# Two-layer transformer trunk on one core: eight products of the first output projection done as split products, in a new order around row tile 0

## The diff under test

Four things are done.

- The products of both halves of row tile 1 over k 0 to 3 (eight plain products) become split products (`mix_split`). For this ACT and DVE split, at the end of the attention loop, the first four blocks of the rows of tile 1 and the pieces 10 and 12 into slots 1 and 2.
- PE's order after the loop is new: 12 products of the split half 0, then the memory heads of tile 0, then the rest of half 0 of tile 1 and so on, with the memory heads of tile 1 last but for some of half 1.
- ACT copies the last unit's result behind the square sum of tile 0, and the third FFN piece (piece 16) is split on ACT and DVE directly before the rows of tile 0, where it stood behind the norm of tile 1.
- For short units ACT copies both banks of turned probabilities, DVE none.

Two semaphores are renamed (`mem_high`, `mem_low` to `early_high`, `early_low`) and counted on.

```diff
+        def out_parts(hf):
+
+            return w_hi[:, 1 + hf, :], w_lo[:, 1 + hf, :]
...
+            def mix_split(hf):
+
+                label = ("mix", 0, 1, hf)
+                begin(label, 2 + hf)
+                pe.wait_ge(early_low, MEM_PARTS + hf + 2)
+                w = [y.rearrange("p (c n) -> p c n", c=4) for y in out_parts(hf)]
+                for k in range(4):
+                    ins = thrice(bank(2 + hf), [y[:, k, P:2 * P] for y in (x_hi, x_lo)], [y[:, k, :] for y in w],
+                                 k == 0, False)
+                ins.then_inc(used, 1)
+                n_used[0] += 1
+                cut0_free[4 + hf] = (used, n_used[0])
...
-            mix_part(0, 1, {0: w[0]}, head_k, 2)
-            weigh_unit(UNITS0[-1])
+            out_free[0], out_free[1] = cut0_free[4], cut0_free[5]
+            mix_split(0)
             pe.wait_ge(*bk.empty(("o", UNITS0[-2][0])))
             mix_part(0, 0, w, memory_k, 0)
+            mix_part(0, 1, {0: w[0]}, head_k[4:], 2)
+            weigh_unit(UNITS0[-1])
+            mix_split(1)
             pe.wait_ge(*bk.empty(("o", UNITS0[-1][0])))
             mix_part(0, 1, {0: w[0]}, memory_k, 2)
-            mix_part(0, 1, {1: w[1]}, range(KD - 1), 2)
+            mix_part(0, 1, {1: w[1]}, range(4, 5), 2)
             turn(FPRE0, "f0T", (4, 5, 6, 7), [0])
-            mix_part(0, 1, {1: w[1]}, [KD - 1], 2)
+            mix_part(0, 1, {1: w[1]}, range(5, KD), 2)
...
             def turned_probs(u, nk):
-                copy(("pT", u, 0), probsT(u)[:, 0, :, 0:nk, :],
-                     bank(4).rearrange("p (h k q) -> p h k q", h=2, k=2)[:, :, 0:nk, :])
+                for b in range(2 if nk == 1 else 1):
+                    copy(("pT", u, b), probsT(u)[:, b, :, 0:nk, :],
+                         bank(4 + b).rearrange("p (h k q) -> p h k q", h=2, k=2)[:, :, 0:nk, :])
...
+                    if s == len(units):
+                        act.wait_ge(*bk.full(("qcT", 0)))
+                        act.activation(x_hi[:, 0:4, P:2 * P], mixT[:, 0:4, P:2 * P], ACT.Copy).then_inc(early_high, 1)
+                        for hf in range(2):
+                            n = OUT_RAW + 2 * hf
+                            act.wait_ge(raw_full[n % RAW], 16 * (n // RAW + 1))
+                            act.wait_ge(*out_free[hf])
+                            act.activation(out_parts(hf)[0], raw[:, n % RAW, :], ACT.Copy).then_inc(early_high, 1)
...
             post_norm(POST0, 0, ("mix", 0), spare)
+            mixed(*(UNITS0[-1][x] for x in (0, 2, 3)))
             pre_norm(FPRE0, 0, 0)
+            cut_high0(2)
             raise_turned("f0T", 0)
             post_norm(POST0, 1, ("mix", 0), spare)
-            cut_high0(2)
             pre_norm(FPRE0, 1, 0)
...
             pre_norm(FPRE0, 0, hres)
+            cut_rest(2, FFN0 + 2, CUT0 + 3)
             lower_turned("f0T", 0)
             post_norm(POST0, 1, ("mix", 0), xn)
-            cut_rest(2, FFN0 + 2, CUT0 + 3)
             pre_norm(FPRE0, 1, hres)
```

More of the change, by code:

```diff
@@ L321, in trunk @@
         sink_in, sink_ok = sem("sink_in"), sem("sink_ok")
-        mem_high, mem_low = sem("mem_high"), sem("mem_low")
+        early_high, early_low = sem("early_high"), sem("early_low")
         soft_a, soft_b, soft_high = sem("soft_a"), sem("soft_b"), sem("soft_high")
@@ L437, in trunk @@
         cut0_free = {}
+        out_free = {}
+        OUT_RAW = 2 + CUT0
+        MEM_PARTS = NT + 1
         cut_free = {}
@@ L573, in memory_part @@
                 if x == 0 and n == 0:
-                    pe.wait_ge(mem_high, NT + 1)
+                    pe.wait_ge(early_high, NT + 1)
                 elif n == 0:
-                    pe.wait_ge(mem_low, tt + 1)
+                    pe.wait_ge(early_low, tt + 1)
                 else:
-                    pe.wait_ge(mem_low, NT + 1)
+                    pe.wait_ge(early_low, NT + 1)
                 for c in range(4):
@@ L718, in mix_part @@
                         ins = pe.matmul(bank(b + hf), mixT[:, k, tt * P:(tt + 1) * P], w[hf].at(k, 0, FB),
-                                        start=(k == 0), stop=(k == KD - 1))
+                                        start=(k == 0), stop=(k == KD - 1), skip_group_check=True)
                     if ks[-1] == KD - 1:
@@ L742, in _ @@
             memory_rows(w, 1, range(4))
-            free_after[1] = (mem_low, NT + 1)
+            free_after[1] = (early_low, NT + 1)
             for tt in range(NT):
@@ L1414, in attend @@
                         cut_high0(1)
-                    if s >= 2:
+                    if 2 <= s <= len(units):
                         mixed(*(units[s - 2][x] for x in (0, 2, 3)))
@@ L1457, in _ @@
                 act.activation(mem_x[0][:, :, tt * P:(tt + 1) * P], memT[:, 4:8, tt * P:(tt + 1) * P], ACT.Copy)\
-                    .then_inc(mem_high, 1)
+                    .then_inc(early_high, 1)
             act.wait_ge(raw_full[1], 16)
-            act.activation(w_hi[:, MEM_SLOT, :], raw[:, 1, :], ACT.Copy).then_inc(mem_high, 1)
+            act.activation(w_hi[:, MEM_SLOT, :], raw[:, 1, :], ACT.Copy).then_inc(early_high, 1)
             def memory_out(tt):
@@ L1862, in turned_probs @@
             def turned_probs(u, nk):
-                copy(("pT", u, 1), probsT(u)[:, 1, :, 0:nk, :],
-                     bank(5).rearrange("p (h k q) -> p h k q", h=2, k=2)[:, :, 0:nk, :])
+                if nk > 1:
+                    copy(("pT", u, 1), probsT(u)[:, 1, :, 0:nk, :],
+                         bank(5).rearrange("p (h k q) -> p h k q", h=2, k=2)[:, :, 0:nk, :])
             def attend(units):
@@ L1877, in attend @@
                         normalise(u, layer, i, (keys[1] - keys[0]) // P)
+                    if s == len(units):
+                        dve.wait_ge(early_high, MEM_PARTS + 1)
+                        dve.tensor_tensor(x_lo[:, 0:4, P:2 * P], mixT[:, 0:4, P:2 * P],
+                                          x_hi[:, 0:4, P:2 * P].bitcast(F32), ALU.subtract).then_inc(early_low, 1)
+                        for hf in range(2):
+                            dve.wait_ge(early_high, MEM_PARTS + hf + 2)
+                            high, low = out_parts(hf)
+                            dve.tensor_tensor(low, raw[:, (OUT_RAW + 2 * hf) % RAW, :], high.bitcast(F32),
+                                              ALU.subtract).then_inc(early_low, 1)
             n_part = [0]
@@ L1932, in _ @@
             for tt in range(NT):
-                dve.wait_ge(mem_high, tt + 1)
+                dve.wait_ge(early_high, tt + 1)
                 dve.tensor_tensor(mem_x[1][:, :, tt * P:(tt + 1) * P], memT[:, 4:8, tt * P:(tt + 1) * P],
-                                  mem_x[0][:, :, tt * P:(tt + 1) * P].bitcast(F32), ALU.subtract).then_inc(mem_low, 1)
-            dve.wait_ge(mem_high, NT + 1)
+                                  mem_x[0][:, :, tt * P:(tt + 1) * P].bitcast(F32), ALU.subtract).then_inc(early_low, 1)
+            dve.wait_ge(early_high, NT + 1)
             dve.tensor_tensor(w_lo[:, MEM_SLOT, :], raw[:, 1, :], w_hi[:, MEM_SLOT, :].bitcast(F32), ALU.subtract)\
-                .then_inc(mem_low, 1)
+                .then_inc(early_low, 1)
             scale_first(PRE0, hres)
```

## The program it belongs to

```python
mixed = jnp.concatenate([self_out, cross_out], axis=-1) @ p['w_out']
h = h + rms_norm(mixed, p['attn_post_g'])
xn = rms_norm(h, p['ffn_pre_g'])
y = (jax.nn.silu(xn @ p['w_gate']) * (xn @ p['w_up'])) @ p['w_down']
h = h + rms_norm(y, p['ffn_post_g'])
```

## The kernel as it stood

| What | us |
|---|---|
| median of 3 runs (1359.5 to 1360.41) | 1359.71 |
| the profiled execution | 1359.98 |
| its span, first to last instruction | 1358.1 |
| PE busy in the span | 1346.1 (99%) |
| DVE, ACT busy | 374.2, 295.7 |
| attention loop of layer 0 ends, out projection runs on | 78.6 |
| first FFN product of layer 0 | 109.7 |
| first expert product | 480.3 |

### Profiler output for the unedited kernel

One profiled execution on the slowest core, in us unless ns is written; L12 is line 12 of the kernel. 1 busy time (PEld: TensorE's weight loads), 2 busy tenths in 40 slices (PEclk: granted clock), 3 DMA queues, 4 the chain that ended last, 5 costly groups with the idle time before them and its releaser, 6 DMA issues.

```text
span 1358.1 us, 25921 instructions
## 1 busy us (share of the span) xinstructions
PE 1346.1 (99%) x11463; PEld 679.5 (50%) x11463; DVE 374.2 (28%) x424; ACT 295.7 (22%) x417; POOL 97.1 (7%) x233
## 2 busy tenths in 40 slices
PE   9999999999999999999999999999999999999997
PEld 7857888888889743333333333333333333333332
DVE  6846555555665521101101101101010110110111
ACT  6545333334577610010000000000001001001002
POOL 3002000000100161010010010001001001000001
PEclk9999999999999999999999999999999999999999
DMA  9709555555634399999999999999999999999993
GB/s 317 259 16 325 187 187 186 188 190 184 211 125 147 139 364 383 420 416 421 420 414 421 421 416 419 420 417 419 421 418 417 420 420 416 420 419 418 420 391 112
DMA packets 97432, 445.66 MB, mean 328 GB/s; under 512 B 10792, under 2 KB 21232, under 8 KB 64816
## 3 DMA queue, kind: packets, MB, share of 16 engines
q1 hardware_dynamic: 92192, 432.08, 80.7%
q0 software_dynamic: 3936, 11.98, 2.6%
q10 hardware_dynamic: 1200, 0.01, 0.1%
HBM read 437.06 MB, written 6.98 MB: 327 GB/s over the span
## 4 chain that ended last, share of the span: by engine, by line
PE 96%; DVE 2%; ACT 1%; issue 0%; DMA 0%; POOL 0%; DVEq 0%; POOLq 0%; ACTq 0%
PE psum L1262 43%; PE psum L1277 14%; PE psum L597 8%; PE psum L599 8%; PE psum L598 8%; PE psum L1281 7%; PE psum L718 2%; PE psum L761 1%; PE psum L564 1%; PE psum L528 0%; PE psum L884 0%; DVE reg_a L1859 0%; PE psum L580 0%; DVE nmax L1840 0%; PE psum L673 0%; PE psum L684 0%
## 5 line engine op out<-in xcount | busy, mean ns | idle before, releaser
L1262 PE MATMUL psum<-ring,reg_a 128*32 128x384 f32 (+1 forms) x6144 | 578.8, 539 | 0.0
L1262 PEld LDWEIGHTS psum<-ring,reg_a 128*32 128x32 f32 x6144 | 200.0, 110 | 376.6 <-issue 376.5
L2248 DVE TENSOR_TENSOR work<-memb,psum 128x1152 f32<-128x1152 f32 (+1 forms) x16 | 39.9, 2496 | 516.9 <-PE psum L1262 516.9
L1277 PE MATMUL psum<-ring,reg_b 128*32 128x512 f32 x1024 | 121.6, 592 | 0.0
L1890 DVE TENSOR_TENSOR w_lo<-raw,w_hi 128x2048 fp32r<-128x2048 f32 x42 | 96.1, 2291 | 81.6 <-ACT w_hi L1428 81.5
L597 PE MATMUL psum<-w_hi,x_hi 128*128 128x512 f32 (+2 forms) x304 | 117.0, 385 | 0.4 <-DVE x_lo L1885 0.2
L599 PE MATMUL psum<-w_hi,x_lo 128*128 128x512 f32 (+2 forms) x304 | 115.3, 379 | 0.0
L598 PE MATMUL psum<-w_lo,x_hi 128*128 128x512 f32 (+2 forms) x304 | 115.1, 379 | 0.0
L1725 ACT ACTIVATE memb<-psum 128x1152 f32<-128x1152 f32 (+1 forms) x16 | 20.6, 1290 | 385.1 <-PE psum L1262 385.1
L1428 ACT ACTIVATE w_hi<-raw 128x2048 fp32r<-128x2048 f32 x42 | 80.4, 1917 | 94.1 <-PE psum L599 94.1
L1277 PE MATMUL psum<-ring,reg_a 128*32 128x512 f32 x768 | 91.2, 592 | 0.0
(11 more groups left out here) (335 smaller groups left out, 1174.8 us busy)
## 6 DMA issues: line engine op xcount, KB each, us to landing
ring<-in_l_w_down SPq DMA_DIRECT2D x112, 1024.0 KB, 22.6
ring<-in_l_w_gate SPq DMA_DIRECT2D x64, 1024.0 KB, 22.8
ring<-in_l_w_up SPq DMA_DIRECT2D x64, 1024.0 KB, 22.6
ring<-in_l_w_gate SPq DMA_DIRECT2D x64, 768.0 KB, 21.2
ring<-in_l_w_up SPq DMA_DIRECT2D x64, 768.0 KB, 21.7
raw<-in_l_w_gate SPq DMA_DIRECT2D x14, 1024.0 KB, 5.3
raw<-in_l_w_up SPq DMA_DIRECT2D x14, 1024.0 KB, 5.2
raw<-in_l_w_down SPq DMA_DIRECT2D x14, 1024.0 KB, 5.5
```

Of the source, the lines that this page charges most:

```text
L1262: ins = pe.matmul(psum[G * c:G * c + G, b0 + g, 0:w], picked[:, g, k, :], x[:, w * c:w * c + w], start=(k == 0), stop=(k == KD - 1), skip_ ...
L1277: pe.matmul(psum[G * q:G * q + G, 6, :], h[:, g, 2 * i + c, :], x[:, c, hf * 512:(hf + 1) * 512], start=(first and c == 0), stop=(final an ...
L2248: dve.tensor_tensor(x.rearrange("p (g c r) -> p g c r", g=NGRP, r=G), act_e[:, 0:NGRP * w].rearrange("p (g r c) -> p g c r", g=NGRP, r=G), ...
```

## Forecast, written ahead of the run

PE was taken as the bound, with 96% of the chain that ended last. 1359.98 + 2.6 (shift) + 1.8 (half clock) = 1364.4 us profiled, 1364.1 us for the median; range 1361.3 to 1365.8 us.

## Timing with the edit

Change in run time: +0.38%.

The changed kernel takes **1365.03 us** (median of 6 runs, 1364.54 to 1365.36) beside 1359.61 us for the kernel before on the same chip (6 runs, 1359.23 to 1360.41): a ratio of 1.0038, with an interval of 1.0028 to 1.0049. It is 5.4 us slower; 4.4 us were forecast, and 1365.03 lies in the forecast range. The profiled execution took 1365.07 us, with a span of 1362.9 us.

A forecast was written before the change was run, and what follows sets the result against it.

The forecast's parts named there:

- The hole: PE idle 5.9 us before the first FFN product, from 107.60 to 113.46 us, while the third piece's late load holds ACT and DVE.
- The landing: Load of the third FFN piece: issued at 103.4 us, landing 5.1 us later, at 108.5 us.
- The first FFN product: Layer 0, after the output projection: PE starts it at 113.46 us instead of 109.71.
- loop gain: Attention loop: DVE loses three copies of short units, ACT takes them; 0.5 us gained, half of the upper end.
- The split products: Output projection on PE: eight plain products (6.9 us) become 24 split ones (5.5 us), 1.4 us less.
- Splitting the weights: Weights and rows split on ACT and DVE during PE's run of 11 products (9.44 us); cost nothing.
- The shift at the full clock: Tile 1's transposes start at 120.36 us, not 117.54, but take 0.87 instead of 1.09: +2.6 us, passed to the end.
- the 30 products: 24 gate and 6 up products on PE before tile 1's transposes, 0.23 us each, 6.9 us in all.
- The clock: PE's clock falls to half in the 5.9 us idle stretch; the first gate products pay 1.8 us.
- That the clock stays: Rival: PE idles before the first FFN product but at full clock; 1362.3 us, 1361.5 to 1363.2; chance 0.28.
- That ACT becomes the bound of the attention loop: Rival: the three copies cost up to 1.3 us instead of gaining 0.5; 1365.9 us; chance 0.07.
- The faster rival: Third FFN piece landed by 102.6 us does not hold ACT; 2.7 us less, 1357.0 us; chance 0.07.

The follow-up runs named there:

- the filled hole: The changed kernel plus 24 unread identity products on PE behind the last plain product of the output projection; 1363.39 us, ratio 1.0026.
- the repetition: The changed kernel run once more with nothing altered; 1365.14 us (5 runs), ratio 1.0038.
- the move alone: The kernel before with only the third FFN piece's split moved ahead of the rows of tile 0, on ACT and DVE; 1362.22 us, ratio 1.0018.
- the new order with plain products: The changed kernel with the third piece's split back behind tile 1's norm, the split products plain again and their feeding splits removed; 1359.54 us, ratio 0.9999.
- the copies alone: The kernel before with only ACT copying both banks of short units and DVE none; 1359.70 us, ratio 0.9997.
- the move undone: The changed kernel with the third FFN piece's split put back behind the norm of tile 1, on ACT and DVE; 1358.19 us, ratio 0.9989.

## Afterwards

### Why the prediction was right, and where it was off

| kernel | median us | what it says |
|---|---|---|
| before | 1359.62 | |
| copies, new order, plain products | 1359.54 | order and copies: nothing |
| with the split products | 1358.19 | 1.35 us gained |
| with the piece ahead of the rows: the change | 1365.14 | 6.95 us lost |
| the change, hole filled | 1363.39 | 1.75 us of them is the clock (2.3 in the trace) |
| the change, load released early | 1357.53 | the whole loss gone, and 0.7 us more |

*The hole* was forecast at 5.9 us and is 6.03. Its cause is the one named: the load waits for half 0 of tile 1, ACT and DVE wait for the load, and the rows wait in line behind their split. The chain of after shows these steps one by one, and undoing the move takes all of it away. The landing took 5.28 us, not 5.1. The same move on the kernel before makes a hole of 2.49 us only. There the load goes out at 101.16 and PE has products until 108.87 us; in the change these are 102.70 and 106.97. Counted from the turn of the first unit (59.32 and 59.11 us), the load goes out 1.75 us later in the change and PE runs dry 1.69 us earlier. The new order, with the split products in it, had moved both ends of the race the wrong way, and that makes up 3.4 of the 3.5 us between the two holes.

*The first FFN product* was to start 3.75 us later than before; with the traces aligned by 0.81 us it starts 113.00 + 0.81 - 109.71 = 4.10 us later. The difference of 0.35 us is as much as a loop gain of 0.33 us instead of 0.5 and a landing of 5.28 instead of 5.1 make.

*The split products* were put at 1.4 us and measured 1.35. Splitting the weights was put at nothing, behind the 11 products, and PE shows no wait ahead of either group of 12.

*The size.* The mechanism held, but 5.4 us were measured where 4.4 were forecast, and in the trace both terms of the sum came out higher. The shift at the full clock was put at 2.6 us. In the filled hole the transposes of tile 1 end 61.85 us behind the turn of the first unit, before 58.71: 3.1 us. Of the 0.5 us more, 0.35 are the later first FFN product and 0.18 the 30 products, which take 7.08 us instead of 6.9. The transposes behind them held: they come without a wait, in 0.87 us.

*The clock* was the other term: "I take the fall ... at **1.8 us**, near the lower end because PE was also idle in part of that start". In the trace it is 2.3 us, and 2.75 in the repetition. The medians divide the loss otherwise, 3.8 us for the shift (1363.39 - 1359.62) and 1.75 for the clock. Their intervals are too wide to decide, so 1.75 doesn't confirm the 1.8. The reason given for the lower end does not hold. These windows of the kernel before show PE busy all the time there (second number of a line the length, third PE's busy time):

```profile
4.00:5.00 1.00, 1.00 (x6) 1.00 (x6) 0.00 (x0) 0.53 (x1) 0.00 (x0) 1.00 1.04 397
5.00:6.00 1.00, 1.00 (x7) 1.00 (x6) 0.08 (x1) 0.62 (x2) 0.21 (x2) 1.00 1.05 420
6.00:8.00 2.00, 2.00 (x9) 1.72 (x8) 1.30 (x2) 0.71 (x1) 0.55 (x1) 1.00 1.01 390
8.00:10.00 2.00, 2.00 (x11) 1.23 (x10) 0.07 (x1) 0.95 (x3) 1.40 (x7) 1.00 1.06 406
```

They also print a granted clock of 1.00 for that start. That PE ran at half there is read from durations alone (eight transposes in 1.92 us, then in 1.04), so the bounds of 1.7 to 3.0 us were less firm than the prediction made them.

*The rivals.* That the clock stays was given 0.28 on the ground that the fall needs a hole about as long as the 5.2 us at the end of the old trace. That was the wrong condition: here the clock fell 4.1 us after the last product, and in the trace of the move alone a hole of 2.49 us was followed by half clock too. The 5.2 us were one value of a spread: at the end of the ten traces the clock fell between 1.9 us (the move alone) and 5.3 us (the new order with plain products) after the last product. So 0.7 us less of a hole would not have been safe. The filled hole shows the other side: products that nobody reads kept the granted clock at 1.00. The Trainium skill ("TensorE: Matmul & The Clock Gate", Part 1) says that the array is throttled by default and that activity releases this; the filled hole agrees with it. That ACT becomes the bound of the attention loop and makes it longer is excluded by the copies alone, whose loop is 0.33 us shorter. The faster rival, a piece that has landed in time, was put at 1357.0 us; the early release makes it so, and measures 1357.53.

**The version that beats both** is that one: 1357.53 us, 2.1 us below the kernel before and 7.6 below the change. It needs the change's own move, and one different release of a buffer.

### What to carry to other kernels

Before a step is moved forward in an engine's queue, look up when its input lands and what releases that load; a step that was free behind its neighbours holds them all once it stands ahead of them. If the load's buffer is already free earlier, release it there first: here that turned a loss of 5.4 us into a gain of 2.1. And count a hole on PE twice: for its length, and for the products behind it that may run at half clock; filling it with unused products gave back 1.75 us of 6.95 by the medians.

### What the runs showed of the hardware

In the trace of the move alone the granted clock fell to half after a hole of 2.49 us on PE. It fell only when PE had been at work again for about 1.1 us (111.36 to 112.5 us) and was back at full near 115.9. In the changed kernel it fell 4.1 us into a hole of 6.03 and came back 4.9 us after the work resumed; in the repetition, the same kernel, it fell 5.0 us into a hole of 5.91 and came back 5.8 us after. At the end of the ten traces, where no product follows, it fell 1.9 to 5.3 us after the last one, 5.2 in the kernel before. So neither the length of a hole nor the kernel told when the clock falls. Waits of 0.3 to 0.7 us, as in the move undone and the filled hole, were each followed by products at the full clock.
